# First FFN's input product of group b in seven block products in place of eight, on eight Trainium2 cores

**Profiler page.** The page is one execution under the profiler, slowest core; times in us unless marked ns, Lnnn a source line. Parts: engine busy times, 40 slices in busy tenths (PEclk is TensorE's granted clock), DMA queues, the critical chain, the costliest instruction groups (busy, mean ns, idle before and its releaser), DMA issues.

```text
span 1541.7 us, 25178 instructions; the slowest of 8 cores (1522.0 to 1541.7 us)
## 1 busy us (share of the span) xinstructions
PE 1452.6 (94%) x9341; PEld 863.5 (56%) x9410; DVE 846.9 (55%) x1223; ACT 558.3 (36%) x875; POOL 133.1 (9%) x246
## 2 busy tenths in 40 slices
PE   2999999999999999999999899999899999899995
PEld 1666666544444567756654464444788765344454
DVE  0243324564113466762376487248788536799456
ACT  1221112253111365562126466112555311555334
POOL 2001111001011000000000001000000011001000
PEclk9999999999999999999999999999999999999998
DMA  9999999779669787669575965738365597466822
GB/s 203 164 166 188 202 179 197 129 120 217 97 96 173 119 227 180 161 137 155 108 170 110 256 183 126 162 65 177 58 136 107 130 184 134 72 125 127 186 68 97
DMA packets 94904, 227.08 MB, mean 147 GB/s; under 512 B 10768, under 2 KB 36112, under 8 KB 94608
## 3 DMA queue, kind: packets, MB, share of 16 engines
q0 software_dynamic: 37072, 126.93, 51.5%
q1 hardware_dynamic: 57136, 96.40, 20.3%
q10 hardware_dynamic: 576, 2.14, 0.4%
HBM read 299.64 MB, written 40.11 MB: 220 GB/s over the span
## 4 chain that ended last, share of the span: by engine, by line
PE 79%; DMA 8%; DVE 5%; issue 4%; ACT 3%; SPq 1%; POOL 0%; DVEq 0%; ACTq 0%; POOLq 0%
PE ps L391 55%; PE ps L488 16%; PE ps L737 4%; DMA VS<-R 3%; PE ps L616 3%; DMA ring<-w_ada 2%; DMA XS<-w_ada 1%; DVE VB L1122 1%; DVE VB L1125 1%; DVE R L1122 1%; PE ps L409 1%; DVE hB L1122 1%; DMA XS<-tp_dr 1%; ACT scr L804 1%; ACT L804 1%
## 5 line engine op out<-in xcount | busy, mean ns | idle before, releaser
L391 PE MATMUL ps<-R,ring 128*128 128x348 bf16 (+1 forms) x2229 | 382.5, 331 | 9.1 <-DMA ring<-ffn_w_in 5.4
L391 PEld LDWEIGHTS ps<-R,ring 128*128 128x128 bf16 x2240 | 218.4, 98 | 167.3 <-issue 9.6
L391 PE MATMUL ps<-hB,ring 128*128 128x512 bf16 x1311 | 295.8, 383 | 11.7 <-ACT scr L804 5.8
L391 PE MATMUL ps<-hA,ring 128*128 128x348 bf16 x1824 | 277.6, 311 | 6.2 <-ACT scr L804 3.5
L804 ACT ACTIVATE scr<-ps 128x1024 f32<-128x1024 f32 (+3 forms) x174 | 141.6, 814 | 378.6 <-PE ps L391 335.8
L391 PEld LDWEIGHTS ps<-hA,ring 128*128 128x128 bf16 x1824 | 176.0, 97 | 101.3 <-issue 7.9
L391 PEld LDWEIGHTS ps<-hB,ring 128*128 128x128 bf16 x1344 | 131.8, 99 | 170.2 <-issue 18.3
L1122 DVE TENSOR_TENSOR R<-ps,scr 128x1024 bf16<-128x1024 f32 (+2 forms) x64 | 69.5, 1096 | 196.8 <-PE ps L391 159.1
L804 ACT ACTIVATE scr<-VB 128x1044 f32<-128x1044 f32 (+3 forms) x56 | 51.5, 919 | 304.7 <-DVE VB L1125 115.5
L1125 DVE SCALAR_TENSOR_TENSOR VB<-ps,modT,XS 128x1044 f32<-128x1044 f32 (+4 forms) x48 | 44.6, 931 | 87.8 <-PE ps L391 59.8
L1728 POOL DMA_DIRECT2D ring<-ffn_w_in x88 | 47.0, 538 | 464.6 <-PE ps L391 241.0
(11 more groups left out here) (221 smaller groups left out, 1662.2 us busy)
## 6 DMA issues: line engine op xcount, KB each, us to landing
ring<-ffn_w_in POOLq DMA_DIRECT2D x88, 512.0 KB, 8.2
ring<-w_in POOLq DMA_DIRECT2D x40, 512.0 KB, 9.5
ring<-ffn_w_out POOLq DMA_DIRECT2D x48, 352.0 KB, 9.4
XS<-tp_dr SPq DMA_DIRECT2D x48, 288.0 KB, 4.6
ring<-w_ada POOLq DMA_DIRECT2D x18, 512.0 KB, 11.6
tp_dr<-VS SPq DMA_DIRECT2D x32, 288.0 KB, 10.3
XS<-x_b SPq DMA_DIRECT2D x16, 512.0 KB, 11.0
VS<-R SPq DMA_DIRECT2D x128, 64.0 KB, 6.8
```

Source lines behind the costliest of these rows:

```text
L391: ins = e.matmul(o, lt, rt[:, c0:c0 + n], start=(k == 0), stop=(k == nk - 1))
```

**Timings so far.**

| what | value |
| --- | --- |
| time, median of 3 runs | 1539.83 us (1538.67 to 1541.92) |
| the profiled execution's own time | 1543.25 us |
| its span, slowest core (all cores 1522.0 to 1541.7) | 1541.7 us |
| PE busy | 1452.6 us (94%) |
| DVE busy | 846.9 us (55%) |
| ACT busy | 558.3 us (36%) |
| mean granted clock of TensorE, by core | 0.987 to 0.993 |

**Reference program.**

```python
def swiglu(h, w_in, w_out):
    gt, up = jnp.split(h @ w_in, 2, axis=-1)
    return (jax.nn.silu(gt) * up) @ w_out

def decoder_layer(x, c, conv_prev, pool_prev, pos0, ...):
    ...
    h = x * (1 + sc1) + sh1
    x = layer_norm(DN_ALPHA * x + FFN_RES * gt1 * swiglu(h, ffn1_w_in, ffn1_w_out), ln1_g, ln1_b)
    h = x * (1 + sc2) + sh2
    m, new_conv, new_pool = hybrid_mixer(h, conv_prev, pool_prev, pos0, ...)
    x = layer_norm(DN_ALPHA * x + gt2 * m, ln2_g, ln2_b)
    h = x * (1 + sc3) + sh3
    x = layer_norm(DN_ALPHA * x + FFN_RES * gt3 * swiglu(h, ffn2_w_in, ffn2_w_out), ln3_g, ln3_b)

# in hybrid_mixer, the pooling branch:
    mixed = jnp.einsum('btgi,gij->btgj', pooled, pool_w)
    y_b = (mixed * pool_scale) @ w_pool_out
```

**Modification.**

- f1b is computed with `winograd` and a new block layout Q1. Its three token sums lie in the XS buffers and its weight sums in VS; the first token and weight sums are made during o1a.
- The carried convolution state is loaded into hB (before: VS) and reduced at the end of f1a; the pool state is loaded during o1a and reduced there (both before: during f1b).
- The loads of pool_w, of both halves of w_pool_out and of the first three residual chunks of o1b are issued only when the last product of f1b has ended. `fold_scale` moves from f1b to o1b, behind its second residual chunk. The 16 fold steps run from the middle of o1b's chunk 2 to the middle of its chunk 7 (before: chunk 1 to behind chunk 7).
- In `resid` the LayerNorm sums of a chunk are made right behind it, no longer one chunk later. This holds for all residual stages that use it for sums.

```diff
-        wsum = {"f2a": wsums(VS), "f2b": wsums(xs_bf)}
+        wsum = {"f1b": wsums(VS), "f2a": wsums(VS), "f2b": wsums(xs_bf)}
...
+        Q1 = Quad(GB, h_t["b"], [xs_bf[:, 4176:6224], xs_bf[:, 0:2048], xs_bf[:, 2048:4096]], h_t["a"], ([0], [1]), [2], [3])
...
         def fold_src(half):
-            o = 0 if half else FO
+            o = FO if half else 0
...
-        def sx_buf(n):
-            return VS[:, 0:2 * KC * n].bitcast(F32).rearrange("p (c n) -> p c n", n=n)
+        sx480 = h_t["b"][:, :, :].rearrange("p c n -> p (c n)")[:, 0:2 * KC * 480].bitcast(F32).rearrange("p (c n) -> p c n", n=480)
+        sx240 = VS[:, 0:2 * KC * 240].bitcast(F32).rearrange("p (c n) -> p c n", n=240)
...
+        MID_FOLDS = [(), (), (0,), (3,), (6,), (9,), (12,), (15,)]
+        FOLDS = [(), (), (1, 2), (4, 5), (7, 8), (10, 11), (13, 14), ()]
 # TensorE
-            ffn_in(GB, "f1b", "0b", hook_f1b)
+            winograd(GB, Q1, "f1b", "0b", lambda u: bg.step(1) if paced("f1b", u) else None)
...
             def hook_o1b(oc):
-                if oc:
-                    fold_step(2 * oc)
-                    fold_step(2 * oc + 1)
+                for n in FOLDS[oc]:
+                    fold_step(n)
             def mid_o1b(oc):
-                if oc == 1:
-                    fold_step(0)
-                    fold_step(1)
+                for n in MID_FOLDS[oc]:
+                    fold_step(n)
 # ScalarE
             def h0b(c):
+                V.wait_ge(e, ("scs", KC - 1))
...
-            ffn_in(GB, "f1b", [(V, ("sum", "1a"))], lambda j: bg.step(1))
+            winograd(Q1, "f1b", "1a", lambda u: bg.step(1) if paced("f1b", u) else None)
 # VectorE
                 if summed:
-                    if oc > 0:
-                        sums(g, st, name, oc - 1, r0, n)
-                    if oc == KC - 1:
-                        sums(g, st, name, oc, r0, n)
+                    sums(g, st, name, oc, r0, n)
...
             def hook_f1a(j):
...
+                if j >= 15:
+                    sample_conv_state(j - 15)
+                if j == FC - 1:
+                    sample_conv_state(KC - 1)
...
                 resid(GA, "o1a", "1a", oc, 2, chunk(VB, GA, oc), True)
...
+                if oc == 4:
+                    A.wait_ge(e, ("h", "0b", 3))
+                    token_sum(Q1, "f1b", 1)
+                if oc in (4, 5):
+                    for c in range(4 * oc - 16, 4 * oc - 12):
+                        sample_pool_state(c)
+                if oc == 6:
+                    A.wait_ge(e, ("h", "0b", 7))
+                    for i in (2, 3, 4):
+                        token_sum(Q1, "f1b", i)
+                    weight_sum("f1b", 0, 3, 2, 1, 4)
...
-            ffn_in(GB, "f1b", hook_f1b)
+            winograd(GB, Q1, "f1b", lambda u: bg.step(1) if paced("f1b", u) else None)
             bg.drain()
             for oc in range(KC):
+                if oc == 2:
+                    fold_scale()
 # GpSimd (loads)
             def load_fold(half):
-                for i in range(8):
-                    V.wait_ge(e, ("poolw", i))
                 if half:
-                    for c in range(KC):
-                        V.wait_ge(e, ("sps", c))
+                    for i in range(8):
+                        V.wait_ge(e, ("poolw", i))
+                else:
+                    P.wait_ge(e, ("p", "f1b", FC - 1, 3))
...
-                if j == 21:
-                    load_fold(0)
-            ffn_in(0, "f1b", hook_f1b)
-            ffn_out(0, "o1b", lambda oc: load_fold(1) if oc == 2 else None)
+            def hook_o1b(oc):
+                if oc in (3, 4):
+                    load_fold(oc - 3)
+            ffn_in(0, "f1b", lambda j: None)
+            ffn_out(0, "o1b", hook_o1b)
 # SyncE (loads and stores)
+            bg.drain()
+            P.wait_ge(e, ("p", "f1b", FC - 1, 3))
+            for c in range(3):
+                if c == 1:
                     e.dma_start(out=VS[:, FO:FO + SLOT].bitcast(F32), in_=pool_w[:, :]).then_inc(*DM("s_pw").mark(0, step=16))
...
                 feed("o1b", x_d["b"], None, GB.W, c)
```

More of the change, by code:

```diff
@@ L208, in emit, with __init__ @@
         class Quad:
-            def __init__(self, g, hh, tbuf, other, xb, yb, cb):
+            def __init__(self, g, hh, tbufs, other, xb, yb, cb):
                 self.H = (NP + SW if g.s else NP) // 2
@@ L219, in __init__ @@
                 self.b21, self.b22 = hh[:, 4:8, 0:H], hh[:, 4:8, H:W]
-                self.t1, self.t2, self.t4 = [kn(tbuf[:, i * 2088:i * 2088 + 4 * H], H) for i in range(3)]
+                self.t1, self.t2, self.t4 = [kn(a[:, 0:4 * H], H) for a in tbufs]
                 self.t3 = self.b12
@@ L231, in split @@
                 return a.rearrange("p (t n) -> p t n", n=self.w)
-        QA = Quad(GA, h_t["a"], xs_bf, h_t["b"], ([0, 1], [2, 3]), [6, 7], [4, 5])
-        QB = Quad(GB, h_t["b"], VS, h_t["a"], ([0], [1]), [2], [3])
+        thirds = lambda base: [base[:, i * 2088:(i + 1) * 2088] for i in range(3)]
+        Q1 = Quad(GB, h_t["b"], [xs_bf[:, 4176:6224], xs_bf[:, 0:2048], xs_bf[:, 2048:4096]], h_t["a"], ([0], [1]), [2], [3])
+        QA = Quad(GA, h_t["a"], thirds(xs_bf), h_t["b"], ([0, 1], [2, 3]), [6, 7], [4, 5])
+        QB = Quad(GB, h_t["b"], thirds(VS), h_t["a"], ([0], [1]), [2], [3])
         def wblock(v):
@@ L300, in paced @@
         def paced(st, u):
-            return u < 2 or u % 2 == 0 or st == "f2b" and u == FC - 1
+            return u < 2 or u % 2 == 0 or st != "f2a" and u == FC - 1
+        MID_FOLDS = [(), (), (0,), (3,), (6,), (9,), (12,), (15,)]
+        FOLDS = [(), (), (1, 2), (4, 5), (7, 8), (10, 11), (13, 14), ()]
         GATE = {2: 0.5 / ALPHA, 5: 0.5 / ALPHA, 8: 0.5 / ALPHA}
@@ L762, in tensor_program @@
             bg.add(ln_stats(GA, "1a", GA.tiles))
-            def hook_f1b(j):
-                bg.step(1)
-            ffn_in(GB, "f1b", "0b", hook_f1b)
+            winograd(GB, Q1, "f1b", "0b", lambda u: bg.step(1) if paced("f1b", u) else None)
             bg.drain()
             def hook_o1b(oc):
-                if oc:
-                    fold_step(2 * oc)
-                    fold_step(2 * oc + 1)
+                for n in FOLDS[oc]:
+                    fold_step(n)
             def mid_o1b(oc):
-                if oc == 1:
-                    fold_step(0)
-                    fold_step(1)
+                for n in MID_FOLDS[oc]:
+                    fold_step(n)
             ffn_out(GB, "o1b", "f1b", hook_o1b, mid_o1b)
@@ L1357, in sample_conv_state @@
             def sample_conv_state(c):
-                a3 = sx_buf(480)[:, c, :].rearrange("p (s k) -> p s k", k=30)
+                a3 = sx480[:, c, :].rearrange("p (s k) -> p s k", k=30)
                 DM("s_k").wait_ge(e, 2)
@@ L1368, in sample_pool_state @@
                 w = POOL_W[c // 2]
-                a3 = sx_buf(240)[:, c, :].rearrange("p (s k) -> p s k", k=15)[:, :, 16 - w:15]
+                a3 = sx240[:, c, :].rearrange("p (s k) -> p s k", k=15)[:, :, 16 - w:15]
                 DM("sx240").wait_ge(e, 0)
@@ L1634, in vector_program @@
                     ada(9 + oc // 2)
-            bg.add(ln(GA, "1a", "ln1_g", 3, GA.tiles, "o1a"))
[L1637 to L1644, removed]
+                if oc == 4:
[9 more added lines that the diff above has]
+                    weight_sum("f1b", 0, 3, 2, 1, 4)
+            bg.add(ln(GA, "1a", "ln1_g", 3, GA.tiles, "o1a"))
             P.wait_ge(e, ("o", "o1a", 7))
-            ffn_in(GB, "f1b", hook_f1b)
+            for c in range(KC):
+                V.wait_ge(e, ("sps", c))
+            winograd(GB, Q1, "f1b", lambda u: bg.step(1) if paced("f1b", u) else None)
             bg.drain()
             for oc in range(KC):
+                if oc == 2:
+                    fold_scale()
                 DM("xi%d" % (oc % 3)).wait_ge(e, ("o1b", oc))
@@ L1960, in sync_program @@
                 V.wait_ge(e, ("toep", gi))
+                if gi == 1:
+                    e.dma_start(out=sx480, in_=sconvT.rearrange("c p n -> p c n")).then_inc(*DM("sx480").mark(0, step=16))
                 e.dma_start(out=tp_dr[gi], in_=tst[:, gi % 7, :]).then_inc(*DM("tw%d" % (gi % 7)).mark(gi, step=16))
@@ L1968, in sync_program @@
                 e.dma_start(out=XS[:, c % 2, 0:GB.W], in_=x_d["b"][c]).then_inc(*DM("xi%d" % (c % 2)).mark(("0b", c), step=16))
-            for gi in range(NG - 7, NG):
-                DM("tw%d" % (gi % 7)).wait_ge(e, gi)
-            e.dma_start(out=sx_buf(480), in_=sconvT.rearrange("c p n -> p c n")).then_inc(*DM("sx480").mark(0, step=16))
+                if c == 1:
+                    for gi in range(NG - 7, NG):
+                        DM("tw%d" % (gi % 7)).wait_ge(e, gi)
+                    e.dma_start(out=sx240, in_=spoolT.rearrange("c p n -> p c n")).then_inc(*DM("sx240").mark(0, step=16))
             bg.add(ln(GA, "1a", 3, xr_d["a", 1], GA.tiles))
@@ L1992, in sync_program @@
             for oc in range(KC):
-                if oc == 1:
```

(6 more changed lines are left out.)

**Forecast.** TensorE was taken to set the pace where the change acts. Terms: -11.1 (seven products) + 1 (LayerNorm) - 1.5 (folds) - 1.5 (sums) = -13, so 1527 us; range 1519 to 1534 us, faster 0.90.

**Effect.** New time over old: 0.9927, so faster.

The changed kernel takes 1527.64 us (median; 1527.29 to 1532.22) against 1539.25 us before on the same chip: a ratio of 0.9927 with a 95% interval of 0.9912 to 0.9943, 11.6 us faster. The prediction was 1527 us, in a range of 1519 to 1534. Executions in which the cores of a die showed a lower granted clock and that took 4 to 16% longer are left out of every ratio in this document.

What follows compares the result with a forecast made beforehand.

Steps and rivals of the forecast that it cites:

- The input product: First FFN, group b: seven products instead of eight shorten the stage from 154.8 to 143.7 us, gaining 11.1 us before 1 us LayerNorm cost.
- the other group's LayerNorm: In the first FFN's input product of group b: group a's LayerNorm with small sample operations costs an estimated 1 us.
- The model stage: Second FFN's input product of group b, same shape, already seven products: 143.7 us for 616 products, against 135.5 by count.
- The earlier end of the fold steps: Output product's last chunk: folded weights' store, which held ScalarE and TensorE for 1.44 us, is over earlier; gain 1.5 us.
- The LayerNorm sums: Start of second FFN's product: sums end two additions sooner, taking some 1.5 us from a 1.86 us wait on VectorE.
- The mixers: In the mixers VectorE has a backlog, so LayerNorm sums made without deferral change nothing there.
- The strongest counter-case: Output product: loads landing 13 us late for first fold and residuals make TensorE wait; time stays 1540 us; same 0.06.

**Why the prediction was right, and where its terms were off.**

The main cause of the gain is the seven products in the first FFN's input product of group b. That stage went from 155.05 to 146.98 us (medians over the cores, both kernels on one chip), and with this product alone put back to eight block products the kernel took 0.9994 (0.9979 to 1.0009) of the time before, while the changed kernel on that chip took 0.9922 (0.9903 to 0.9942). TensorE was the limit there, with two waits of less than 1 us in 155, and 616 products of 512 columns in place of 704 shortened it.

Term by term:

- The input product was to take 143.7 us as its twin in the second FFN did, 1 us more for the other group's LayerNorm: a gain of 10.1 us. It gained 8.1 us (7.5 in the first two traces). Of that, 6.9 us come with the seven products and 1.1 us with the other moves, the state work that left the stage among them (155.05 to 153.91 us with eight products). The model stage had the right mechanism, but the new stage takes 3.3 us more than the twin and not 1. This term was mis-sized in two places:
  - The clock. The granted clock fell from 1.00 to 0.50 behind a 2.69 us wait of TensorE, which cost 1.6 us: in a variant, cores without the fall took 144.7 us and those with it 146.1 to 146.4. In the trace of before, the twin ran on at 1.00 behind the same wait on six cores, the one that was read among them; on the two others its clock fell too, and it took 145.1 and 145.4 us, so the loss could have been read there. On four of the eight cores of the first trace the clock also fell behind the stage's first wait of 2.23 us; they took 148.0 to 148.3 us against 147.0. That first wait comes in part from the weight sums that VectorE made ahead of the last residual sum: made one chunk earlier, they left 1.56 us.
  - The middle of the stage. Two hidden chunks take 12.74 us there and 12.38 us in the twin, 2.1 us over eight such pairs. VectorE paces it by the trace (46.66 of 51.00 us busy). Moving eight ScalarE activations of 1.24 us each out of the stage left 12.73 us, so these don't make the difference. The 0.36 us agree with the two small sample operations of 0.17 us each that VectorE has in addition in each pair; that these alone make it was argued from the trace, not tried.
  - Against these two, the twin's own longer waits (6.1 us on the core that was read, against 5.5) take 0.6 us off, so 3.1 of the 3.3 us are explained.
- The earlier end of the fold steps, which multiply the pool weights into the pooling output weights, was to bring 1.5 us, by ending a wait of TensorE of 1.44 us behind the first FFN's output product. The wait did end on all cores. What that is worth is not settled: with the last two folds put back behind the last chunk, the kernel took 0.9933 (0.9918 to 0.9948), against 0.9927 and 0.9922, a difference of 1 to 2 us that lies within the intervals, and the first mixer 270.6 us, against 269.9. The wait had been read on one core; in that trace four others had 0.90 to 1.22 us and three had none.
- The LayerNorm sums, made right behind each chunk and no longer one chunk later, were to bring 1.5 us at the start of the second FFN's input product of group b. The wait of 1.86 us there did vanish, yet the stage went from 143.7 to 143.4 us only: behind a later wait, of 2.69 us, the clock now fell to 0.50 on all eight cores, and took the time back. The same product of group a, which the sum did not name, did gain: 1.3 to 1.6 us.
- The mixers were to stay as they were. They did not: with the sums put back to one chunk later, the second mixer's input projections took 72.3 us and no longer 67 to 68, and the kernel 0.9943 (0.9926 to 0.9959), some 3 us more, though the intervals overlap. All three traces with late sums have 70.2 to 72.3 us there, all seven with sums at once 66.5 to 69.5. In return each mixer's output product is 1.1 to 1.4 us longer with the sums made at once (28.5 to 29.6 or 29.9 us), and the tail, which was not in the forecast either, 1.3 to 1.7 us longer than before (with late sums in the changed kernel 0.6 to 0.7).
- The strongest counter-case, loads that land too late in the output product, came to 0.5 to 1.4 us of waiting on TensorE on three cores and none on five: the DMA share rose from 0.88 to 0.95, and the second residual chunk landed, by estimate, some 0.8 us later than VectorE could have used it.

So the total was right (12.5 us on the second chip, 11.6 in the first measurement, 13 forecast) partly by luck, through offsetting errors: the product gained 2 us less than forecast, the forecast gain at the start of the second FFN's product of group b came to 0.3 us, the tail lost 1.3 to 1.7, and the mixers and the product of group a, to which the prediction gave nothing, gained instead.

What stays open: putting the eight products back cost 11 us in the medians of the times, while the stage itself shows 6.9 us and the profiled executions' slowest cores 8.2. Some 3 us of the difference fall in the mixers (2.6 in the first, 0.8 in the second, by the medians over the cores), whose loads landed later in one of the two executions with eight products; no run isolates the reason, and 3 us is about the width of the intervals.

**What to carry to other kernels.**

Where the same transformation already runs in another stage of the kernel, that stage's duration is a better forecast than the count of products (by the count 135.5 us, by the other stage 143.7, measured 147.0), but add what the new stage carries on the engine that paces the model, here VectorE, and read that stage on all cores: two of eight showed the fall of the clock that the new stage then had on every core. A change that takes an idle gap away can be paid back by the clock at the next gap, so compare a stage's granted clock before calling a gap's length a gain. Compare stages by the median of all cores and on one chip: a single core of two executions gave the first mixer a change of 6 us, the medians on one chip 1.2 us.

**What the runs showed of the hardware.**

The clock is not tied to the length of one wait: behind 2.7 us of idle TensorE the granted clock stayed at 1.00 on two cores and fell to 0.50 on six, in the same stage of the same execution (the changed kernel with the weight sums one chunk earlier). These are its two levels, 2.4 and 1.2 GHz. The Trainium skill's page "TensorE: Matmul & The Clock Gate" (section "Part 1: The HAM clock gate") gives these two as the clock's idle and busy states. The Trainium skill says there too that a kernel's count of slow products varies from run to run; the traces agree: in the changed kernel's f1b, the input product of group b in the first FFN, the clock fell twice on four cores in one execution and once on every core in another.

What the engine did before the wait went with the outcome. In the second FFN's input product of group b, the three traces with late LayerNorm sums have a wait of 1.86 us some 18 us ahead of the one of 2.69 us, and behind the latter the clock stayed at 1.00 on 19 of 24 cores. In the seven traces without that earlier wait it fell on all 56. No run tells why.

The cores go in pairs (0 and 1, 2 and 3, 4 and 5, 6 and 7). In 38 of the 40 pairs that the traces of these kernels hold, the core that reached the first mixer later, each counted from its own first instruction, took longer for the two mixers; of two cores that aren't such a pair it was so in 153 of 240 cases. In the changed kernel on the second chip that core took 538.4 to 543.2 us, the other 530.1 to 532.0, though they reached the first mixer only 1.1 to 3.3 us apart. Since every core's times count from its own start, the traces don't show which core was first in fact. Its loads land later, as these lines of the DMA view over the first mixer show (core 0, then core 1, the longer one; median us from issue to landing last):

```profile
ring<-w_conv_out POOLq DMA_DIRECT2D x4, 512.0 KB, 11.7
```

```profile
ring<-w_conv_out POOLq DMA_DIRECT2D x4, 512.0 KB, 14.7
```

Over the four pairs these loads took 11.0 to 12.5 us on the shorter core and 14.5 to 15.3 on the longer. The Trainium skill's page "HBM Reference" (section "Specifications (TRN2)") says that the two cores of a pair share the bandwidth of their memory; the traces fit that, but no run here loads with one core of a pair alone. Which core of a pair takes longer changes from execution to execution; what decides it is open.
